# DeltaNet's triangular blocks solved in groups of 3, 4 and 3 scan steps instead of 4, 4 and 2, with GpSimd taking 26 instead of 20 of the first solve's 31 steps

**Profiler page.** The page is one execution under the profiler, slowest core; times in us unless marked ns, Lnnn a source line. Parts: engine busy times, 40 slices in busy tenths (PEclk is TensorE's granted clock), DMA queues, the critical chain, the costliest instruction groups (busy, mean ns, idle before and its releaser), DMA issues. The chain is left out here.

```text
span 1743.2 us, 21764 instructions
## 1 busy us (share of the span) xinstructions
PE 1545.5 (89%) x8298; PEld 1264.4 (73%) x8298; DVE 1208.6 (69%) x1403; ACT 919.5 (53%) x1308; POOL 307.8 (18%) x371
## 2 busy tenths in 40 slices
PE   6899999988988799898976998199999999999991
PEld 3686788787877689776475787078888888888871
DVE  4872754395655566665798534888888888888873
ACT  5441364376456276543100444167777777777753
POOL 0300500160016685000000443000100010001001
PEclk9999999998998899999978999599999999999996
DMA  9571210050018534211121522389999999999957
GB/s 350 167 268 48 114 49 1 24 170 27 1 57 249 180 109 128 83 32 62 60 97 49 208 96 73 156 344 388 391 377 396 398 390 383 399 399 393 380 205 217
DMA packets 109098, 345.13 MB, mean 198 GB/s; under 512 B 37501, under 2 KB 46998, under 8 KB 84419
## 3 DMA queue, kind: packets, MB, share of 16 engines
q1 hardware_dynamic: 99534, 320.34, 48.7%
q0 software_dynamic: 5328, 18.88, 4.5%
q10 hardware_dynamic: 4133, 4.53, 1.0%
HBM read 301.14 MB, written 37.32 MB: 194 GB/s over the span
## 5 line engine op out<-in xcount | busy, mean ns | idle before, releaser
L3599 DVE TENSOR_TENSOR w_lo<-w_raw,w_hi 128x2048 fp32r<-128x2048 f32 x192 | 438.1, 2291 | 64.2 <-ACT w_hi L3541 64.1
L3541 ACT ACTIVATE w_hi<-w_raw 128x2048 fp32r<-128x2048 f32 x192 | 368.1, 1918 | 142.8 <-PE ps L3486 132.9
L3484 PE MATMUL ps<-w_hi,xsT_hi 128*128 128x512 f32 x512 | 202.1, 395 | 1.1 <-DVE xsT_lo L3604 1.1
L3486 PE MATMUL ps<-w_hi,xsT_lo 128*128 128x512 f32 x512 | 199.8, 390 | 0.0
L3485 PE MATMUL ps<-w_lo,xsT_hi 128*128 128x512 f32 x512 | 199.5, 390 | 0.0
L3452 POOL DMA_INDIRECT moe_sum<-y,idx_col x15 | 30.3, 2020 | 461.2 <-ACT y L3561 430.3
L3484 PEld LDWEIGHTS ps<-w_hi,xsT_hi 128*128 128x128 f32 x512 | 96.3, 188 | 20.7 <-DVE xsT_lo L3604 1.5
L3486 PEld LDWEIGHTS ps<-w_hi,xsT_lo 128*128 128x128 f32 x512 | 96.1, 188 | 20.4
L3485 PEld LDWEIGHTS ps<-w_lo,xsT_hi 128*128 128x128 f32 x512 | 96.2, 188 | 19.1
L3484 PE MATMUL ps<-w_hi,hiddenT_hi 128*128 128x512 f32 x256 | 100.2, 391 | 0.0
L3485 PE MATMUL ps<-w_lo,hiddenT_hi 128*128 128x512 f32 x256 | 99.8, 390 | 0.0
(11 more groups left out here) (610 smaller groups left out, 3626.0 us busy)
## 6 DMA issues: line engine op xcount, KB each, us to landing
w_raw<-in_moe_w_gate SPq DMA_DIRECT2D x64, 1024.0 KB, 6.9
w_raw<-in_moe_w_up SPq DMA_DIRECT2D x64, 1024.0 KB, 8.6
w_raw<-in_moe_w_down SPq DMA_DIRECT2D x64, 1024.0 KB, 8.9
w_mod_row<-in_w_mod SPq DMA_DIRECT2D x32, 512.0 KB, 4.8
w_mod<-in_w_mod SPq DMA_DIRECT2D x8, 1024.0 KB, 17.8
dn_ma<-dn_ma SPq DMA_DIRECT2D x16, 512.0 KB, 4.1
dn_mT<-dn_ma SPq DMA_DIRECT2D x20, 256.0 KB, 3.5
x_tile<-in_x SPq DMA_DIRECT2D x8, 512.0 KB, 15.6
```

The source lines that it names most:

```text
L3484: nc.tensor.matmul(out, h[:, kk, :], wh[w][:, c:c + 512], start=kk == 0, stop=False)
L3486: last = nc.tensor.matmul(out, l[:, kk, :], wh[w][:, c:c + 512], start=False, stop=kk == KD - 1)
L3541: nc.scalar.activation(wh[q % RING][:, :], S.raw[q % RAW][:, :], ACT.Copy).then_inc(s.hi, 1)
L3599: nc.vector.tensor_tensor(wl[q % RING][:, :], S.raw[q % RAW][:, :], wh[q % RING][:, :].bitcast(F32), ALU.subtract).then_inc(s.lo, 1)
```

**Timings so far.**

| what | us |
|---|---|
| median of the runs | 1746.19 |
| profiled execution, its own time | 1745.01 |
| span of the profile | 1743.2 |
| last operation of VectorE on a unit in `dn_a` ends | 576.0 |
| group 0: VectorE's last substitution step ends | 588.36 |
| group 0: VectorE's last five steps, from 585.57 | 2.8 |
| `dn_s`: GpSimd begins (group 1: clear, copy, 31 steps) | 593.54 |
| group 1: last substitution step ends | 634.95 |
| group 2: GpSimd begins, and its last step ends | 637.63, 679.07 |
| group 2: its substitution steps 20 to 25 on GpSimd, from 667.35 | 7.6 |
| group 2: SyncE issues the write of its result | 684.7 |
| last operation of the scan on VectorE ends | 733.6 |

**Reference program.**

```python
m = jnp.where(strict, jnp.einsum('bhnid,bhnjd->bhnij', k_beta, k) * decay, 0.0)
rhs = jnp.concatenate([v * beta[..., None], k_beta * jnp.exp(cum)[..., None]], axis=-1)
sol = lax.linalg.triangular_solve(m + jnp.eye(CHUNK, dtype=m.dtype), rhs, left_side=True, lower=True,
                                  unit_diagonal=True)
u_val, w_key = sol[..., :dv], sol[..., dv:]
...
def step(s, inp):
    qd, ke, uu, ww, aa, dc = inp
    v_new = uu - jnp.einsum('bhcd,bhdv->bhcv', ww, s)
    o = jnp.einsum('bhcd,bhdv->bhcv', qd, s) + jnp.einsum('bhcs,bhsv->bhcv', aa, v_new)
    s = s * dc[..., None, None] + jnp.einsum('bhcd,bhcv->bhdv', ke, v_new)
    return s, o
```

**Patch.** The group bounds become steps 0, 3, 7 and 10. Groups 0, 1 and 2 hold 6, 8 and 6 units. Of group 0, GpSimd takes 26 substitution steps and VectorE 5. GpSimd forms the masked tile and the scaled keys of the first 9 units in `dn_a` instead of 11, and VectorE those of the rest. The buffer that collects the blocks is cleared once, since a group of three steps fills 96 of the 128 partitions, and a collection is two transfers instead of one.

```diff
-HANDED = 20
+HANDED = 26
...
-DN_GROUP = 8
+DN_STEPS = (0, 3, 7, T)
...
-    HEAD = DN_GROUP + 3
+    FIRST, SECOND = 2 * DN_STEPS[1], 2 * DN_STEPS[2]
+    HEAD = FIRST + 3
+    group_of = lambda st: 2 if st >= DN_STEPS[2] else 1 if st >= DN_STEPS[1] else 0
...
-        return 16 * (g + 1) if g < 2 else 32 + 64 * (N - 2 * DN_GROUP)
+        return (32, 64, 64 + 64 * (N - SECOND))[g]
...
-            sp.wait_ge(ma_st[b], stored(b, (g + 1) * DN_GROUP))
-        sp.dma_start(bu[:, :, :].rearrange("q r c -> q (r c)"), A["dn_u"][g]).then_inc(g_in, 16)
+            sp.wait_ge(ma_st[b], stored(b, (FIRST, SECOND)[g]))
+        rows = 16 * (DN_STEPS[g + 1] - DN_STEPS[g])
+        for d in range(2):
+            q = slice(64 * d, 64 * d + rows)
+            sp.dma_start(bu[q, :, :].rearrange("q r c -> q (r c)"), A["dn_u"][g, q, :]).then_inc(g_in, 16)
...
-            for n in range(DN_GROUP):
+            for n in range(FIRST):
                 blocks(n)
                 store(n)
-            store(DN_GROUP)
+            store(FIRST)
+            sp.wait_ge(s.cleared, 1)
             collect(sp, 0)
-            blocks(DN_GROUP)
-            for n in range(DN_GROUP + 1, HEAD):
+            blocks(FIRST)
+            for n in range(FIRST + 1, HEAD):
...
             for n in range(HEAD, N):
-                if n < 2 * DN_GROUP:
+                if n < SECOND:
                     blocks(n)
                 store(n)
...
+            pc(nc.gpsimd.memset(bu[:, :, :], 0.0))
             clear(nc.gpsimd, pc).then_inc(s.cleared, 1)
...
                 if st == 3:
                     sp.wait_ge(s.taken, 1)
-                    for n in range(2 * DN_GROUP, N):
+                    for n in range(SECOND, N):
                         gather(sp, n)
-                if st in (4, 8):
-                    g = st // 4
+                if st in DN_STEPS[1:3]:
+                    g = DN_STEPS.index(st)
                     sp.wait_ge(s.sub, g)
                     put_blocks(sp, g, s.d_st)
                     sp.wait_ge(s.d_st, 16 * g)
```

More of the change, by code:

```diff
@@ L1762, in blocks_at @@
     def blocks_at(st, d):
-        return d * 64 + st % 4 * 16
+        return d * 64 + (st - DN_STEPS[group_of(st)]) * 16
     def gather(sp, n):
@@ L1775, in gathered @@
     def gathered(g):
-        return 16 * (g + 1) if g < 2 else 32 + 64 * (N - 2 * DN_GROUP)
+        return (32, 64, 64 + 64 * (N - SECOND))[g]
     def stored(b, n):
-        return sum(80 if m < 2 * DN_GROUP else 16 for m in range(b, n, DN_RING))
+        return sum(80 if m < SECOND else 16 for m in range(b, n, DN_RING))
     def store_blocks(sp, n, tile, sem):
         _, st, d, _ = U[n]
-        at = st // 4 * P * 1024 + blocks_at(st, d) * 1024
+        at = group_of(st) * P * 1024 + blocks_at(st, d) * 1024
         for b in range(4):
```

**After the run.** Run time went up by 0.8%.

The changed kernel takes 1761.0 us (median of 4 runs, 1759.11 to 1762.15) against 1746.71 us before (4 runs): 14.3 us slower, ratio 1.008 with a 95% interval from 1.0068 to 1.0092. Its profiled span is 1760.3 us, against 1743.2 us.

A forecast was written before the change was run, and what follows sets the result against it. Two hand-overs were taken to bound this part: group 0's solve, opening the scan, and group 1's, met in flight. 13.9 - 0.4 + 1.5 - 3.5 = 11.5 us on 1746.2 gave 1757.7 us, range 1752 to 1763.

The forecast's parts named there:

- The wait before step 3: At scan step 3: group 1's result, solved from the scan's start, is wanted there; its product comes 13.9 us later.
- The scan's earlier opening: Group 0's solve: GpSimd starts 6.9 us earlier, six more steps there cost 2.8; 4.1 us gained, taken as 3.5.
- TensorE at the lower clock after the wait: Behind the stall at step 3, a few products run at the lower clock: about 2.5 us, taken as 1.5.
- small waits given back: Step 4 loses its own 0.36 us wait, counted as 0.4 us; nothing later in the scan has slack.
- Group 2 with over 6 us to spare: Later in the scan: group 2's solve would be over 6 us before it is wanted and costs nothing.

**Why the prediction was right, and where it was off.**

The main cause: group 1 is solved on GpSimd from the start of the scan on, in 31 dependent substitution steps, and neither its start nor its length is changed, but its result is wanted at scan step 3 instead of step 4. The product that needs it can run no earlier than 50.3 us after the scan's first product; step 3 would come at 36.4 us. In the changed kernel TensorE waits 13.29 us there. With the group bounds and the split of the first solve put back, and the new clearing and two-part collection kept, the kernel took 1746.7 us, the time before; with the new bounds and only the split put back it took 1758.06 us; with that one solve cut to 16 of its 31 steps, it took 1744.0 us and the wait was gone.

- **The wait before step 3, forecast at 13.9 us by putting step 3's product where step 4's had been.** Right: from step 0's product to step 3's the distance grew from 36.41 to 50.33 us, 13.92 us. The bound holds from the scan's start whatever lies ahead of it: with GpSimd doing 20 steps of the first solve instead of 26, the distance was 50.37 us.
- **The scan's earlier opening, forecast at 3.5 us.** Right in kind, a little large: 3.2 us. GpSimd took the first group's blocks 6.7 us earlier (6.9 forecast). From there to the end of the solve it took 43.7 us instead of 39.7, 3.9 us more, where 2.8 had been worked out from undisturbed steps and 0.6 allowed for slowing by VectorE and for later stores; the other 1.2 us are in the first 20 steps, which took GpSimd 30.1 us instead of 29.0. Another 0.45 us was gained between the end of the solve and the first product (5.9 us instead of 6.35), which the forecast did not have. The price of the six steps comes from their size: the 231-element multiply took 0.59 us on GpSimd and 0.40 us on VectorE, the 31-element one 0.24 and 0.19 us. The Trainium skill (GPSIMD Engine Reference, Engine selection) advises VectorE for element-wise work and puts GpSimd at about twice its time for two inputs; these steps show 7.5 us against 4.8 us for the same six, only 1.6 times. With the old split of that solve the scan's first product came 2.2 us earlier and the kernel took 1758.06 us instead of 1761.0.
- **TensorE at the lower clock after the wait, forecast at 1.5 us, and small waits given back.** Right in kind. The eight products of step 3 took 2.07 us instead of 1.16, and from step 3 to step 4 it was 15.00 us instead of the usual 13.35, 1.65 us more. Two small waits of the kernel before, 0.36 us before step 4 and 0.51 us before step 8, are gone, and the two steps that held them, 13.92 us each, are 0.57 us shorter each; the forecast had counted 0.4 us for the first and nothing for the second. Net 0.5 us, where 1.1 was forecast. The granted clock of the stretch from 626.3 to 643.8 us, in most of which the changed kernel waits, was 0.80 there and 1.00 before. The Trainium skill (TensorE: Matmul & The Clock Gate, What's actually happening) says that an idle array drops to 1.2 GHz and gets 2.4 GHz back after a time of work; the changed kernel's trace agrees, with 2.07 us after the wait against 1.16 us, 1.8 times. The size of this term isn't fixed, and the wait is not its only occasion: with the old split of the first solve, TensorE was at the lower clock already ahead of the wait, and step 3 took 15.77 us instead of 15.00.
- **Group 2 with over 6 us to spare.** Right for the changed kernel: the solve ended at 681.10 us and its write was issued at 688.30 us. But those 7 us are there only because the stall had held up the scan, which the forecast didn't say. With groups of 4, 3 and 3 steps, where group 1 is in time, group 2 was late by 5.26 us and the kernel took 1754.67 us.
- **The sum, 11.5 us slower, 1757.7 us.** In the DeltaNet stretch the traces give 11.23 us: -3.18 + 13.92 + 0.49. That this is so near 11.5 is in part luck, as the opening gained 0.3 us less than forecast and the rest of the scan lost 0.6 us less. The medians differ by 14.3 us, with an interval from about 11.9 to 16.1 us (0.0068 and 0.0092 of 1746.7). The term that is short is one that the sum didn't have: the rest of the kernel, 3.1 us. Of these, the traces have 0.7 us behind the scan. The profiled execution lagged by 5.15 us ahead of DeltaNet, in unchanged code, but the kernel with the old bounds, whose trace has a lag of 5.8 us at the same place, had the median of before, so this trace can't say that the change brings it about. What the 3.1 us are stays open; runs of the kernel before spread over more than that, 1740.84 to 1751.52 us on one chip.

**What to carry to other kernels.**

When work done ahead in batches is regrouped, put two clocks side by side for every batch: when its result can be there (start of its solve, length, write and read-back) and when the consumer wants it. A first batch made smaller opens the pipeline earlier, but brings forward the deadline of every later one; here 3.2 us were gained at the opening and 13.9 us lost at the next hand-over. A wait that has vanished under another one isn't gone: take the first stall away and look again, as with groups of 4, 3 and 3.

In the changed kernel a batch took GpSimd 41 us whether it filled 128 partitions (group 1, 595.71 to 637.08 us) or 96 (group 2, 639.78 to 681.10 us), and with the wait for the write between them the two began 44 us apart. An undisturbed scan step took 12.2 to 13.35 us, so a group of three steps doesn't cover the solve of the next one.

**What the runs showed of the hardware that was not expected.**

TensorE's clock can fall without a wait. In the kernel with the shortened solve, PE was busy 33.6 of the 37.2 us up to step 3, with gaps under half a microsecond in the last step. Even so the last 14 products before step 3 took 1.83 us where the changed kernel's took 1.08, and step 3's eight took 2.02 us. The kernel with the new bounds and the old split shows the same at the same place, 1.84 us. The kernel before, which does the same work there and was busy 32.9 of 36.4 us, ran those 14 products in 1.08 us with a granted clock of 1.00. What makes the difference isn't shown. In the changed kernel the products ahead of the wait ran in 1.08 us and those behind it at the lower clock; how much of the 1.65 us would have come without the wait is not known.

The same unchanged code ahead of DeltaNet reached `dn_a` at 508.99 us in one trace and at 510.86, 511.66, 514.14, 514.40 and 514.77 us in the five others. Two profiled spans of such kernels can differ by some 5 us for that reason alone, which is why the stretches here are measured from a mark inside the stage.
